# The last layer norm: a quarter of the output is normalised on GpSimd, beside DVE

## The chip, the cores and the metric

The kernel runs on one core of one Trainium2 chip. Its time is the device time of one execution in microseconds. Five engines work in parallel, each through its own queue of instructions, and meet only at semaphores: TensorE (PE), VectorE (DVE), ScalarE (ACT), GpSimd (POOL) and SyncE (SP), which here only issues transfers.

## The reference

A trunk of two post-norm layers over 256 tokens of 1024 channels in float32. The first has two kinds of attention heads and a dense feed-forward; the second has chunked attention and a mixture of eight experts, of which each token takes two. Each sub-layer ends in a layer norm, and the last one's result is the output:

```python
def layer_norm(x, g, b):
    xf = x.astype(jnp.float32)
    mu = jnp.mean(xf, axis=-1, keepdims=True)
    var = jnp.mean(jnp.square(xf - mu), axis=-1, keepdims=True)
    return ((xf - mu) * lax.rsqrt(var + LN_EPS) * g + b).astype(x.dtype)
...
            ffn = moe_swiglu(x, w_router, b_router, w_gate, w_up, w_down)
            x = layer_norm(alpha * x + ffn, odd_ln2_g[i], odd_ln2_b[i])
    return x
```

## The kernel before

The 256 tokens are two tiles of 128 partitions (TT = 2), each 1024 columns wide. Every engine's queue is written out by hand in program order, with waits on counting semaphores; nothing is reordered. Weights stream in from memory; each piece is split into two parts, and three matmuls (L651 to L653) stand for one product. The experts run one after the other over the tokens that picked them. At the end the last expert's output is put back in token order by small matmuls (L985, L987), and DVE's `add_output` (L1867) adds it, weighted, to `y_sum`, 512 columns at a time, with the row sums beside it.

Then comes `norm(3, y_sum, 4)`, the fourth and last layer norm. `y_sum` is in SBUF, as are `norm_gb` (gain in row 0, bias in row 1, both spread over the partitions) and the one-column statistics in `small`: `neg_mean`, `squares`, `std`, `rstd`. For each tile:

- DVE forms `neg_mean` from the sums (`mean`, L1576) and counts up `ln_mean`.
- `centre` (L1539, one DVE operation on 1024 columns) writes (y_sum + neg_mean) * gain into PSUM. It has two tensor inputs in SBUF.
- Beside it ScalarE squares the centred row with a running sum (L1232, `ln_sq_done`) and takes the root (L1235, `ln_std`).
- `scale` takes the reciprocal of the root (L1545, `ln_rstd`) and then twice, for 512 columns each, writes PSUM * rstd + bias back to `y_sum` (L1550, `ln_done`). Its tensor inputs are one in PSUM and one in SBUF.

For this norm DVE's order is: sums and mean of tile 0, `centre(0)`, sums and mean of tile 1, `scale(0)`, `centre(1)`, `scale(1)`. SyncE waits for each 512-column half and stores it (L539): four transfers of 256 KB, and then it waits until all have landed.

GpSimd's last work is to fetch rows of earlier experts' outputs with indirect transfers (L640). `y_tok` is a buffer in SBUF in which ScalarE leaves an expert's output for GpSimd to store; after the second last expert nobody uses it.

Of the kernel before, what the change touches and what calls it, by code (L numbers as in the profile page):

```python
# [23 lines left out]
ALU = mybir.AluOpType  # L24
# [4 lines left out]
D = 1024  # L29
T = 256  # L30
TT = T // P
# [135 lines left out]
def trunk_kernel(nc, x, xT, ln_g, ln_b, w_in, gn_g, w_out, w_gate, w_up, w_down, w_qkv, bias_win,  # L167
                 w_out2, w_router, b_router, e_gate, e_up, e_down, tables, consts, out):
    ctx = ExitStack()
    with ctx:  # L170
        def sem(name):
            return ctx.enter_context(nc.semaphore(name))

        def sb(stack, name, shape, dt=F32):
            return stack.enter_context(nc.sbuf_tensor(name, shape, dt))
# [8 lines left out]
        norm_gb = sb(ctx, "norm_gb", [P, 2, D])  # L184
# [7 lines left out]
        neg_mean, squares, std, rstd = (small[:, n:n + TT] for n in (6, 8, 10, 12))  # L192
        spare = small[:, 14:15]
        shift, part_mean, first_sq, part_var, gap_sq, offset = (halves[:, n, :] for n in range(6))
        squares_before = (0, 2 * TT, 4 * TT, 5 * TT, 6 * TT)
# [49 lines left out]
        y_sum = sb(st, "y_sum", [P, TT, D])  # L245
# [20 lines left out]
        y_tok = sb(st, "y_tok", [P, D])  # L266
# [25 lines left out]
        def bank(n):  # L292
            return ps[:, n, :]
# [12 lines left out]
        def two(v):  # L306

            return v.rearrange("p (b n) -> p b n", b=2)
# [8 lines left out]
        aux_landed = [sem(f"aux_landed{n}") for n in range(8)]  # L317
# [36 lines left out]
        ln_mean = sem("ln_mean")  # L354
        ln_centred = sem("ln_centred")
        ln_rstd = sem("ln_rstd")
# [6 lines left out]
        ln_sq_done = sem("ln_sq_done")  # L363
        ln_std = sem("ln_std")
        ln_done = sem("ln_done")
        x_turned = sem("x_turned")
        ff_silu = sem("ff_silu")
        ff_prod = sem("ff_prod")
# [119 lines left out]
        def _(sp):  # L488
# [45 lines left out]

            for t in range(TT):
                for h in range(2):
                    sp.wait_ge(ln_done, 12 + 2 * t + h + 1)
                    c = slice(h * 512, (h + 1) * 512)
                    sp.dma_start(out[t * P:(t + 1) * P, c], y_sum[:, t, c]).then_inc(stored, 16)  # L539
            sp.wait_ge(stored, 16 * 2 * TT)  # L540
# [3 lines left out]
        def _(pool):  # L544
# [91 lines left out]
            for n in range(2 * TT):  # L636
                t, c = n // 2, n % 2
                if n >= 2:
                    pool.wait_ge(y_merged, n - 1)
                pool.indirect_dma_start(  # L640
                    out=y_row[:, c, :], out_offset=None, in_=y_dram,
                    in_offset=bass.IndirectOffsetOnAxis(ap=row_i[:, c, t:t + 1], axis=0),
                    bounds_check=LAST * P - 1).then_inc(y_row_landed[c], 16)


        @block.tensor
# [767 lines left out]
        def _(dve):  # L1414
# [83 lines left out]
            for step, n in PLAN_0:  # L1498
# [21 lines left out]
                elif step == "sb_scores":  # L1520

                    b0 = 4 + 2 * (n % 2)
                    dve.wait_ge(sb_log, n + 1)
                    if n >= 2:
                        dve.wait_ge(sb_summed, n - 1)
                    dve.scalar_tensor_tensor(out=sb_l[:, n % 2], in0=ps[:, b0:b0 + 2, 0:384], scalar=0.0,
                                             in1=sb_e[:, n % 2], op0=ALU.max, op1=ALU.add).then_inc(sb_softplus, 1)
                elif step == "sb_values":
                    b0 = 4 + 2 * (n % 2)
# [3 lines left out]
            def norm(n, v, b0):  # L1533
# [2 lines left out]

                def centre(t):
                    dve.wait_ge(ln_mean, TT * n + t + 1)
                    dve.scalar_tensor_tensor(out=ps[:, b0 + 2 * t:b0 + 2 * t + 2, :], in0=two(v[:, t, :]),  # L1539
                                             scalar=neg_mean[:, t:t + 1], in1=two(norm_gb[:, 0, :]),  # L1540
                                             op0=ALU.add, op1=ALU.mult).then_inc(ln_centred, 1)

                def scale(t):
                    dve.wait_ge(ln_std, TT * n + t + 1)
                    dve.reciprocal(rstd[:, t:t + 1], std[:, t:t + 1]).then_inc(ln_rstd, 1)  # L1545
                    dve.wait_ge(ln_rstd, TT * n + t + 1)
                    dve.wait_ge(ln_centred, TT * n + t + 1)
                    for h in range(2):
                        c = slice(h * 512, (h + 1) * 512)
                        dve.scalar_tensor_tensor(out=v[:, t, c], in0=bank(b0 + 2 * t + h), scalar=rstd[:, t:t + 1],  # L1550
                                                 in1=norm_gb[:, 1, c], op0=ALU.mult, op1=ALU.add
                                                 ).then_inc(ln_done, 1)
# [40 lines left out]
                for t in range(TT):  # L1593
# [10 lines left out]
                    if t == 0:  # L1604
                        dve.wait_ge(aux_landed[2], 32 * (n + 1))
                        centre(0)
                scale(0)
                centre(1)
                scale(1)

            def split_xT(n, b0):
# [44 lines left out]
            for step, n in PLAN_1:  # L1656
                b0 = 4 + 2 * (n % 2)
                if step == "rest":
                    rest_unit(U_QKV + n)
                elif step == "scores":  # L1660

                    dve.wait_ge(c_scored, n + 1)
                    if n >= 2:
# [3 lines left out]
                                             scalar=HD ** -0.5, in1=bias[:, :, P:T], op0=ALU.mult,  # L1667
                                             op1=ALU.add).then_inc(c_biased, 1)
                    dve.scalar_tensor_tensor(out=c_s[:, n % 2, :, P:P + T], in0=ps[:, b0:b0 + 2, P:P + T],
                                             scalar=HD ** -0.5, in1=bias, op0=ALU.mult,  # L1670
                                             op1=ALU.add).then_inc(c_biased, 1)
# [27 lines left out]
            def step(i, wait=True):  # L1699
# [3 lines left out]
                if wait:  # L1703
# [23 lines left out]
                                          in1=picked[:, :, :].rearrange("p t e -> p (t e)"), op0=ALU.add,  # L1727
                                          op1=ALU.mult))
# [285 lines left out]
```

## Time and profile before

| | us |
|---|---|
| median of 3 runs | 1430.81 |
| lowest and highest of them | 1430.45, 1432.1 |
| the profiled execution's own time | 1430.69 |
| its span, first to last instruction | 1428.9 |

A profile records one execution. The difference of its time and its span, 1.79 us, lies around the span. Times in the rows are counted from the span's start. A row of a timeline has the start, the duration, the engine, the line, the operation, output <- inputs with the shape, and how many it stands for; in brackets how long the engine had been idle before, and what released it. With several instructions in a row the duration is that of all together.

### The profile page before, as it was taken

The numbers are of one execution on the slowest core, as the hardware profiler recorded it, in microseconds if no ns is written. First come the engines' busy times: TensorE is split into PE (matmuls) and PEld (weight loads), VectorE is DVE, ScalarE is ACT, GpSimd is POOL, SyncE is SP. The second block draws the span as 40 slices with busy tenths as digits, with TensorE's granted clock in tenths as the row PEclk, the third lists the DMA queues.
The fourth block names the chain that finished last, engine by engine and source line by source line (L and its number), as shares of the span: only waits on it lengthen the run. The fifth ranks groups of instructions, "written<-read, shape, count | busy, mean of one in ns | idle before, by whom it ended". The sixth has DMA issues, their size and how long they took to land.

```text
span 1428.9 us, 19291 instructions
## 1 busy us (share of the span) xinstructions
PE 1408.6 (99%) x7102; PEld 1182.5 (83%) x7102; DVE 1153.2 (81%) x909; ACT 950.8 (67%) x792; POOL 60.6 (4%) x87
## 2 busy tenths in 40 slices
PE   9999999999999999999999999999999999999996
PEld 7987888889878888888888888888888888888885
DVE  6465777645657899988898898898889889889997
ACT  5376444344655776877777687687777768768774
POOL 0011000000001000000000000000000000001000
PEclk9999999999999999999999999999999999999999
DMA  9932755557334999999999999999999999999992
GB/s 360 333 119 94 230 179 202 180 177 265 136 131 150 330 367 382 355 395 396 346 396 394 356 375 394 396 343 395 397 341 396 394 359 380 395 395 340 395 395 93
DMA packets 197114, 444.98 MB, mean 311 GB/s; under 512 B 7216, under 2 KB 30768, under 8 KB 196800
## 3 DMA queue, kind: packets, MB, share of 16 engines
q1 hardware_dynamic: 191856, 425.22, 81.1%
q0 software_dynamic: 4656, 18.45, 3.4%
q8 instruction: 37, 0.61, 0.2%
q10 hardware_dynamic: 544, 0.52, 0.1%
q14 instruction: 21, 0.17, 0.0%
HBM read 438.41 MB, written 5.77 MB: 311 GB/s over the span
## 4 chain that ended last, share of the span: by engine, by line
PE 93%; DVE 3%; ACT 2%; issue 1%; POOL 0%; DMA 0%; DVEq 0%
PE ps L651 26%; PE ps L653 26%; PE ps L652 26%; PE ps L865 6%; PE ps L867 3%; PE ps L1022 2%; ACT w_hi L1120 1%; DVE w_lo L1418 0%; PE ps L977 0%; PE ps L658 0%; DVE x_tok L1564 0%; PE ps L753 0%; DMA ret_qkT<-xT 0%; PE ps L741 0%; DVE ps L1539 0%
## 5 line engine op out<-in xcount | busy, mean ns | idle before, releaser
L1813 DVE TENSOR_TENSOR w_lo<-raw,w_hi 128x2048 fp32r<-128x2048 f32 x261 | 595.7, 2290 | 85.1 <-ACT w_hi L1318 84.0
L1318 ACT ACTIVATE w_hi<-raw 128x2048 fp32r<-128x2048 f32 x261 | 500.9, 1919 | 168.5 <-PE ps L653 168.5
L651 PE MATMUL ps<-w_hi,g_hi 128*128 128x512 f32 x672 | 266.2, 396 | 0.0
L653 PE MATMUL ps<-w_lo,g_hi 128*128 128x512 f32 x672 | 262.1, 390 | 0.0
L652 PE MATMUL ps<-w_hi,g_lo 128*128 128x512 f32 x672 | 261.8, 390 | 0.0
L1418 DVE TENSOR_TENSOR w_lo<-raw,w_hi 128x2048 fp32r<-128x2048 f32 x67 | 153.3, 2290 | 83.0 <-ACT w_hi L1120 83.0
L1120 ACT ACTIVATE w_hi<-raw 128x2048 fp32r<-128x2048 f32 x67 | 128.3, 1915 | 126.7 <-PE ps L867 67.4
L1813 DVE TENSOR_TENSOR xT_both<-raw,xT_both 128x2048 fp32r<-128x2048 f32 x72 | 164.7, 2288 | 12.5 <-ACT xT_both L1318 12.4
L1318 ACT ACTIVATE xT_both<-raw 128x2048 fp32r<-128x2048 f32 x72 | 138.1, 1918 | 46.9 <-PE ps L653 46.9
L651 PE MATMUL ps<-w_hi,mT_hi 128*128 128x512 f32 x384 | 150.9, 393 | 0.0
L653 PE MATMUL ps<-w_lo,mT_hi 128*128 128x512 f32 x384 | 149.7, 390 | 0.0
L652 PE MATMUL ps<-w_hi,mT_lo 128*128 128x512 f32 x384 | 149.4, 389 | 0.0
L653 PEld LDWEIGHTS ps<-w_lo,g_hi 128*128 128x128 f32 x672 | 126.1, 188 | 26.9
L652 PEld LDWEIGHTS ps<-w_hi,g_lo 128*128 128x128 f32 x672 | 126.3, 188 | 24.9
L651 PEld LDWEIGHTS ps<-w_hi,g_hi 128*128 128x128 f32 x672 | 126.3, 188 | 24.7
L865 PE MATMUL ps<-xT_both,w_hi 128*128 128x512 f32 x352 | 122.1, 394 | 0.7 <-DVE xT_both L1422 0.7
L867 PE MATMUL ps<-xT_both,w_lo 128*128 128x256 f32 x352 | 97.5, 277 | 0.0
L653 PE MATMUL ps<-xT_both,g_hi 128*128 128x512 f32 x224 | 87.2, 389 | 0.0
L651 PE MATMUL ps<-xT_both,g_hi 128*128 128x512 f32 x224 | 87.1, 389 | 0.0
L652 PE MATMUL ps<-xT_both,g_lo 128*128 128x512 f32 x224 | 87.1, 389 | 0.0
L653 PEld LDWEIGHTS ps<-w_lo,mT_hi 128*128 128x128 f32 x384 | 72.1, 188 | 15.3
L652 PEld LDWEIGHTS ps<-w_hi,mT_lo 128*128 128x128 f32 x384 | 72.1, 188 | 14.6
(299 smaller groups left out, 1998.9 us busy)
## 6 DMA issues: line engine op xcount, KB each, us to landing
raw<-e_gate SPq DMA_DIRECT2D x112, 1024.0 KB, 7.9
raw<-e_up SPq DMA_DIRECT2D x112, 1024.0 KB, 8.2
raw<-e_down SPq DMA_DIRECT2D x112, 1024.0 KB, 8.1
raw<-w_qkv SPq DMA_DIRECT2D x12, 1024.0 KB, 5.1
raw<-w_in SPq DMA_DIRECT2D x11, 1024.0 KB, 18.6
raw<-w_gate SPq DMA_DIRECT2D x11, 1024.0 KB, 5.4
raw<-w_up SPq DMA_DIRECT2D x11, 1024.0 KB, 5.1
raw<-w_down SPq DMA_DIRECT2D x11, 1024.0 KB, 4.9
```

The source lines that it names most:

```text
L651: pe.matmul(o, a_hi, b_hi, start=first, stop=False, skip_group_check=True)
L652: pe.matmul(o, a_lo, b_hi, start=False, stop=False, skip_group_check=True)
L653: return pe.matmul(o, a_hi, b_lo, start=False, stop=last, skip_group_check=True)
L865: pe.matmul(o, hi[:, k, w], xT_both[:, k].rearrange("p a t -> p (a t)"), start=k == 0, stop=False, skip_group_check=True)
L867: m = pe.matmul(o[:, 0:T], lo[:, k, w], xT_hi[:, k, :], start=False, stop=k == KC - 1, skip_group_check=True)
L1022: m = pe.transpose(bank(6)[:, c * P:(c + 1) * P], m_h[:, b % 2, c * P:(c + 1) * P], ident)
L1120: act.activation(w_hi[:, u % SPLIT, :], raw[:, u % RAW, :], ACT.Copy).then_inc(hi_ready, 1)
L1318: act.activation(moe_hi(j), raw[:, u % RAW, :], ACT.Copy).then_inc(hi_ready, 1)
L1418: dve.tensor_tensor(w_lo[:, u % SPLIT, :], raw[:, u % RAW, :], w_hi[:, u % SPLIT, :].bitcast(F32), ALU.subtract).then_inc(lo_ready, 1)
L1813: dve.tensor_tensor(moe_lo(j), raw[:, u % RAW, :], moe_hi(j).bitcast(F32), ALU.subtract).then_inc(lo_ready, 1)
```

## The change

In the last norm, tile 1's columns 512 to 1023 leave DVE. `centre(1)` covers columns 0 to 511 only, and `scale(1)` runs for the first half only. GpSimd does the second half in four operations on 512 columns, each waiting for the one before: add `neg_mean`, multiply by the gain, multiply by `rstd`, add the bias. The values between them stay in `y_tok` in SBUF; the last operation writes `y_sum`. SyncE's fourth store waits for a new semaphore, `last_done`.

```diff
@@ SyncE
             for t in range(TT):
                 for h in range(2):
-                    sp.wait_ge(ln_done, 12 + 2 * t + h + 1)
+                    if t == 1 and h == 1:
+                        sp.wait_ge(last_done, 1)
+                    else:
+                        sp.wait_ge(ln_done, 12 + 2 * t + h + 1)
@@ GpSimd, behind the last row fetch
+            half, mid = y_sum[:, 1, 512:D], y_tok[:, 0:512]
+            pool.wait_ge(aux_landed[2], 32 * 4)
+            pool.wait_ge(ln_mean, TT * 4)
+            pool.tensor_scalar(mid, half, neg_mean[:, 1:2], None, ALU.add).then_inc(last_centred, 1)
+            pool.wait_ge(last_centred, 1)
+            pool.tensor_tensor(mid, mid, norm_gb[:, 0, 512:D], ALU.mult).then_inc(last_centred, 1)
+            pool.wait_ge(last_centred, 2)
+            pool.wait_ge(ln_rstd, TT * 4)
+            pool.tensor_scalar(mid, mid, rstd[:, 1:2], None, ALU.mult).then_inc(last_centred, 1)
+            pool.wait_ge(last_centred, 3)
+            pool.wait_ge(ln_sq_done, squares_before[3] + 2)
+            pool.tensor_tensor(half, mid, norm_gb[:, 1, 512:D], ALU.add).then_inc(last_done, 1)
@@ DVE, centre(t)
+                    if n == 3 and t == 1:
+                        dve.scalar_tensor_tensor(out=bank(b0 + 2), in0=v[:, 1, 0:512], scalar=neg_mean[:, 1:2],
+                                                 in1=norm_gb[:, 0, 0:512], op0=ALU.add, op1=ALU.mult
+                                                 ).then_inc(ln_centred, 1)
+                        return
@@ DVE, scale(t)
-                    for h in range(2):
+                    for h in range(1 if n == 3 and t == 1 else 2):
```

On DVE, the last rows of the queue before, from tile 1's mean on (`small` holds all the one-column statistics, `ps` is PSUM; in brackets the semaphores waited for):

```order
L1576 TENSOR_SCALAR small<-small 128x1 [waits y_added]
L1545 RECIPROCAL small<-small 128x1 [waits ln_std]
L1550 SCALAR_TENSOR_TENSOR y_sum<-ps,small,norm_gb 128x512 [waits ln_centred,ln_rstd]
L1550 SCALAR_TENSOR_TENSOR y_sum<-ps,small,norm_gb 128x512
L1539 SCALAR_TENSOR_TENSOR ps<-y_sum,small,norm_gb 128x1024 [waits ln_mean]
L1545 RECIPROCAL small<-small 128x1 [waits ln_std]
L1550 SCALAR_TENSOR_TENSOR y_sum<-ps,small,norm_gb 128x512 [waits ln_centred,ln_rstd]
L1550 SCALAR_TENSOR_TENSOR y_sum<-ps,small,norm_gb 128x512
```

and the same place of the changed kernel, whose lines have other numbers (L1599 is the mean, L1568 the reciprocal, L1573 the scaling, L1558 the new half centring):

```order
L1599 TENSOR_SCALAR small<-small 128x1 [waits y_added]
L1568 RECIPROCAL small<-small 128x1 [waits ln_std]
L1573 SCALAR_TENSOR_TENSOR y_sum<-ps,small,norm_gb 128x512 [waits ln_centred,ln_rstd]
L1573 SCALAR_TENSOR_TENSOR y_sum<-ps,small,norm_gb 128x512
L1558 SCALAR_TENSOR_TENSOR ps<-y_sum,small,norm_gb 128x512 [waits ln_mean]
L1568 RECIPROCAL small<-small 128x1 [waits ln_std]
L1573 SCALAR_TENSOR_TENSOR y_sum<-ps,small,norm_gb 128x512 [waits ln_centred,ln_rstd]
```

The centring has half the columns, one scaling is gone, and the reciprocal of tile 1 still stands behind the centring.

On GpSimd, the end of the changed kernel's queue; before, the row with x2 was its last work:

```order
L645 DMA y_row<-y_dram,row_i 128x1024 [waits y_stored,rows_ready]
L645 DMA y_row<-y_dram,row_i 128x1024
L645 DMA y_row<-y_dram,row_i 128x1024 [waits y_merged] x2
L653 TENSOR_SCALAR y_tok<-y_sum,small 128x512 [waits ln_mean,aux_landed2]
L655 TENSOR_TENSOR y_tok<-y_tok,norm_gb 128x512 [waits last_centred]
L658 TENSOR_SCALAR y_tok<-y_tok,small 128x512 [waits ln_rstd,last_centred]
L661 TENSOR_TENSOR y_sum<-y_tok,norm_gb 128x512 [waits ln_sq_done,last_centred]
```

The four operations stand behind everything else in GpSimd's queue, and the third of them waits for DVE's reciprocal too.

## Rows read from the trace of the kernel before

**Rows 1.** The page: the span, and part 1, each engine's busy time.
```profile
span 1428.9 us, 19291 instructions
PE 1408.6 (99%) x7102; PEld 1182.5 (83%) x7102; DVE 1153.2 (81%) x909; ACT 950.8 (67%) x792; POOL 60.6 (4%) x87
```

**Rows 2.** Busy time by stretch; the last 13.47 us.
```profile
core 0: us, PE busy (x) PEld busy (x) DVE busy (x) ACT busy (x) POOL busy (x), PEclk, DMA share, GB/s
1415.43:1428.90 13.47, 2.27 (x8) 1.35 (x8) 9.93 (x20) 5.64 (x10) 0.00 (x0) 0.78 0.21 79
```

**Rows 3.** Timeline of DVE from tile 1's mean on.
```profile
1422.02 0.21 DVE L1576 TENSOR_SCALAR small<-small 128x1 f32<-128x1 f32 x1
1422.15 0.15 DVE L1545 RECIPROCAL small<-small 128x1 f32<-128x1 f32 x1
1422.34 1.41 DVE L1550 SCALAR_TENSOR_TENSOR y_sum<-ps,small,norm_gb 128x512 f32<-128x512 f32 x2
1423.66 1.28 DVE L1539 SCALAR_TENSOR_TENSOR ps<-y_sum,small,norm_gb 128x1024 f32<-128x1024 f32 x1
1424.86 0.15 DVE L1545 RECIPROCAL small<-small 128x1 f32<-128x1 f32 x1
1425.05 1.41 DVE L1550 SCALAR_TENSOR_TENSOR y_sum<-ps,small,norm_gb 128x512 f32<-128x512 f32 x2
```

**Rows 4.** Timeline of ScalarE, tile 1's squares and root.
```profile
1422.27 1.12 ACT L1232 ACTIVATE ps<-y_sum,small 128x1024 f32<-128x1024 f32 x1 [1.41 <-DVE small L1576]
...
1423.54 0.29 ACT L1235 ACTIVATE small<-small 128x1 f32<-128x1 f32 x1
```

**Rows 5.** SyncE's third and fourth store, and L539's time from issue to landing.
```profile
1425.83 0.33 SPq L539 DMA_DIRECT2D out<-y_sum  x1
...
1426.49 0.33 SPq L539 DMA_DIRECT2D out<-y_sum  x1
...
DMA to landing us min/median/max: 2.0/2.1/2.1
```

**Rows 6.** L1550 by its durations (min/median/max in ns).
```profile
L1550 DVE SCALAR_TENSOR_TENSOR y_sum<-ps,small,norm_gb x4: 741/746/750, 1422.3 to 1425.7; 128x512 f32<-128x512 f32 x4
```

**Rows 7.** Timeline of GpSimd, its last work.
```profile
1371.21 2.31 POOL L640 DMA_INDIRECT y_row<-y_dram,row_i x1 [14.50 <-DVE y_sum L1859]
```

**Rows 8.** Timeline of GpSimd, three pairs of selections in the first layer.
```profile
91.50 1.21 POOL L567 TENSOR_SCALAR_AFFINE_SELECT sb_l<-sb_l 128x256 f32<-128x256 f32 x2 [14.22 <-DVE sb_l L1526]
...
101.08 2.18 POOL L567 TENSOR_SCALAR_AFFINE_SELECT sb_w<-sb_w 128x256 f32<-128x256 f32 x2 [0.75 <-ACT sb_w L1191]
...
112.02 0.77 POOL L567 TENSOR_SCALAR_AFFINE_SELECT sb_l<-sb_l 128x256 f32<-128x256 f32 x2 [7.45 <-DVE sb_l L1526]
```

**Rows 9.** Timeline of DVE at the same places.
```profile
89.02 0.69 DVE L1486 TENSOR_TENSOR rot<-rot,small 128x512 f32<-128x512 f32 x1
...
91.57 0.87 DVE L1486 TENSOR_TENSOR rot<-rot,small 128x512 f32<-128x512 f32 x1
...
100.35 2.29 DVE L1418 TENSOR_TENSOR w_lo<-raw,w_hi 128x2048 fp32r<-128x2048 f32 x1 [0.85 <-ACT w_hi L1120]
...
110.99 0.96 DVE L1526 SCALAR_TENSOR_TENSOR sb_l<-ps,sb_e 128x768 f32<-128x768 f32 x1 [1.91 <-ACT sb_e L1185]
```

**Rows 10.** L567, the selections, by durations, and the instruction ahead of them.
```profile
L567 POOL TENSOR_SCALAR_AFFINE_SELECT ret_s<-ret_s x8: 406/406/407, 52.5 to 76.9; 128x256 f32<-128x256 f32 x8
...
L567 POOLq MODIFY_POOL_CONFIG  x2: 33/35/37, 39.7 to 39.8; - x2
```

**Rows 11.** Timeline of GpSimd between the two layers' last parts.
```profile
446.75 0.97 POOL L597 MEMSET wr_hi<- 128x1024 f32 x1
...
449.22 0.22 POOL L602 MEMSET tri<- 128x128 f32 x1
...
449.52 0.62 POOL L606 TENSOR_SCALAR_AFFINE_SELECT tri<-tri 128x64 f32<-128x64 f32 x1
450.10 0.29 POOL L608 TENSOR_SCALAR_AFFINE_SELECT tri<-tri 128x64 f32<-128x64 f32 x1
```

**Rows 12.** Timeline of DVE at the same place.
```profile
448.71 1.28 DVE L1539 SCALAR_TENSOR_TENSOR ps<-x_tok,small,norm_gb 128x1024 f32<-128x1024 f32 x1
...
450.10 1.41 DVE L1550 SCALAR_TENSOR_TENSOR x_tok<-ps,small,norm_gb 128x512 f32<-128x512 f32 x2
```

More of the change, by code:

```diff
@@ L365, in trunk_kernel @@
         ln_done = sem("ln_done")
+        last_centred = sem("last_centred")
+        last_done = sem("last_done")
         x_turned = sem("x_turned")
```

## The prediction

> **What bounds the kernel now.** I read the page first. TensorE is busy for 1408.6 us of a span of 1428.9 us, DVE for 1153.2 us, GpSimd for 60.6 us [rows 1]. A change that moves a few elementwise operations can therefore only matter where TensorE has nothing left to do. The table by stretches shows where that is: the last 13.47 us, from the first reading of the last product to the end. TensorE does eight small matmuls there, DVE is busy for 9.93 us, GpSimd does nothing at all [rows 2]. Everything the diff touches lies in this stretch, so the whole question is about a few microseconds in 1430.
>
> In the stretch I went through the timelines of DVE, ScalarE and SyncE. DVE forms tile 1's mean at 1422.02 (record 0.21 us, so done at 1422.23), takes tile 0's reciprocal, scales tile 0 in two halves from 1422.34, centres tile 1 over 1024 columns from 1423.66 for 1.28 us, takes tile 1's reciprocal at 1424.86, and scales tile 1 in two halves from 1425.05 to 1426.46 [rows 3]. ScalarE's squares and root for tile 1 are done at 1423.54 + 0.29 = 1423.83 [rows 4], a microsecond before DVE asks for them. So the end is DVE's own queue, not a wait. SyncE issues the third store at 1425.83 and the fourth at 1426.49, 0.03 us after DVE's last record ends; a store lands 2.1 us after its issue, at 1428.6, and 0.3 us later the span ends [rows 5]. The number to follow is the start of the fourth store: 1426.49.
>
> **The change on DVE.** Up to 1423.66 DVE's queue is as before. Then centring covers 512 columns in place of 1024, and the last scaling operation is gone. The 1024-column record has its successor 1.20 us behind it (1423.66 to 1424.86), and the two 512-column scalings of L1550, 1.41 us together at 0.746 us each, start 0.66 us apart [rows 3, 6]. So a half centring costs about 0.67 us and saves 0.53 us; the reciprocal of tile 1 would be written at 1424.33 + 0.15 = 1424.48, and DVE's last half would end at 1424.52 + 0.75 = 1425.27, the third store starting at about 1425.30. Left alone, DVE would release the stores 1.2 us earlier. The fourth store no longer asks DVE, though; it asks GpSimd.
>
> **The change on GpSimd.** GpSimd's last work before is an indirect transfer at 1371.21 [rows 7], so its queue is free and nothing stands behind the four new operations but the end of the program. Each waits for the one ahead of it, the first for tile 1's mean, the third also for tile 1's reciprocal, which stands in DVE's queue behind the half centring. The last also waits for ScalarE's squares (done at 1423.83 at the latest), which costs nothing; if ScalarE were late, this would hold it.
>
> *The wait.* A GpSimd operation that waits for DVE starts 0.07 us after DVE's record ends (110.99 + 0.96 = 111.95, then 112.02) [rows 8, 9]. I take 0.08 us for this and for each wait of GpSimd on itself, which no row shows.
>
> *One input, 512 columns* (operations 1 and 3). No arithmetic tensor operation of GpSimd is in the trace. The nearest rows are the triangular selections, which read and write one tensor: 256 columns in 0.406 us [rows 10] and 64 columns in 0.29 us [rows 11]. Their slope is 0.116 us for 192 columns, which gives 0.406 + 256 x 0.0006 = 0.56 us for 512. A pure write of 1024 columns took 0.97 us and one of 128 columns 0.22 us [rows 11], which gives 0.54 us for 512: the low end. Twice the 256-column record, 0.81 us, is the high end. I take 0.60, near the slope.
>
> *Two inputs, 512 columns* (operations 2 and 4). Low end 0.57 us, if the second input is free (a shade above the slope); high end 1.62 us, twice the high end for one input; I take 1.10 us, nearly twice that value, as if both inputs came one after the other. Only a page has a price for such an operation: the Trainium skill's GPSIMD Engine Reference, Performance versus the Vector engine, has 4497 ns for an addition of 2048 fp32 columns; a quarter of that, called an estimate, is 1.12 us, and would move the sum by 0.04 us. No run here shows it yet.
>
> *The two engines in each other's way.* GpSimd's second operation would run from about 1422.99 to 1424.09, and DVE wants its half centring at 1423.66; both read SBUF, the centring through two inputs (y_sum and norm_gb). The trace shows what such a pair does. The first selection of 64 columns started at 449.52 while DVE ran a full centring (448.71 to 449.99), and took 0.62 us, ending at 450.14; its twin at 450.10 ran beside a scaling, which has one input in PSUM, and took 0.29 us [rows 11, 12]. Two selections of 256 columns, 0.77 us together at 112.02, took 2.18 us at 101.08 behind DVE's 2048-column subtraction from two SBUF inputs, which ended at 102.64 [rows 8, 9]. And the other way: when GpSimd had begun at 91.50, DVE's two-input multiply at 91.57 took 0.87 us, where the same one at 89.02, with GpSimd idle, took 0.69 us [rows 8, 9]. So whichever is later waits about until the other's operation is over, and a DVE operation with a PSUM input is left alone: scaling tile 0 beside operation 1 costs nothing.
> The Trainium skill (SBUF — State Buffer, Who interferes with whom) has this as a rule that speaks against the change: a DVE instruction with two SBUF inputs and a GpSimd instruction that reads SBUF exclude each other, and the second to issue blocks for the whole of the first. By that rule the centring is pushed to 1424.09; without it, it would start at 1423.66. The rows above are of the same sign and size, so the trace agrees.
>
> *The sum.* Mean at 1422.23; operation 1 from 1422.31 to 1422.91; operation 2 from 1422.99 to 1424.09; DVE's half centring held from 1423.66 to 1424.09 (0.43 us); reciprocal written at 1424.09 + 0.67 + 0.15 = 1424.91; operation 3 from 1424.99 to 1425.59; operation 4 from 1425.67 to 1426.77; fourth store at 1426.80. Before it was 1426.49. The end moves by +0.31 us. In the profiled execution: span 1428.9 + 0.3 = 1429.2 us, and with the 1.8 us that lie around the span (1430.69 - 1428.9) 1431.0 us. The median shown is 1430.81, 0.12 us above the profiled execution, so **I predict 1431.1 us**. DVE's own last half ends at 1424.95 + 0.75 = 1425.70, which no store waits for last: what DVE gives up, GpSimd's longer chain takes and a little more.
>
> **Both ends.** Low: 0.54 and 0.57 us. Operation 2 is over at 1423.50, the centring is not touched, the reciprocal is there at 1424.48, operation 3 runs 1424.56 to 1425.10, operation 4 1425.18 to 1425.75, fourth store 1425.78: -0.71 us, 1430.1 us. High: 0.81 and 1.62 us. Operation 2 ends at 1424.82, the reciprocal comes at 1425.64, operation 3 runs 1425.72 to 1426.53, operation 4 1426.61 to 1428.23, fourth store 1428.26: +1.77 us, 1432.6 us. The three runs before lie from 0.4 us below to 1.3 us above their median; I add 0.4 us below and 0.5 us above: 1429.7 to 1433.1.
>
> What a measurement of this kernel can tell from no change is about 0.2%, that is 2.86 us. My forecast and both ends are inside that: the forecast is **no change that can be measured**.
>
> **The rivals.**
> 1. *GpSimd is quick enough and the end comes a little earlier.* With no holding of the centring and my central prices, operation 3 starts at 1424.56 and the fourth store at 1426.37 (-0.12 us, 1430.7 us); with the low prices 1430.1 us. For it: the selections' slope, 0.6 ns a column, is below DVE's own (1.28 us for 1024 columns). Against it: the rows on the two engines' holding, and two SBUF reads through an engine that shows only one-input rows. It decides when operation 2 ends by 1423.66, so at 0.67 us or less. Chance 0.25; within 0.2% either way.
> 2. *The arithmetic operations are far slower on GpSimd than the selections*, and the store of the last quarter waits for a long chain: slower than before. From the forecast another 2.55 us are needed to pass 2.86, so four operations that take 3.4 + 2.55 = 5.95 us together in place of 3.4. At 2 us for each two-input and 1.2 us for each one-input operation the chain ends at: operation 2 1423.59 to 1425.59, reciprocal 1426.41, operation 3 1426.49 to 1427.69, operation 4 1427.77 to 1429.77, +3.31 us, 1434.1 us. For it: GpSimd's indirect transfer record of 2.31 us shows that its software can be slow [rows 7]. Against: every row in which it streams a tensor. Chance 0.04.
> 3. *A first use costs extra.* The four are the program's first arithmetic operations on GpSimd, and they sit on the path that sets the end. If the first of each kind were held by its code coming in, the end would move by that amount. It decides above 2.55 us in all; with 5 us the time is 1436.1 us. Against: the configuration instruction ahead of the selections took 33 to 37 ns, and all eight of the first group took 406 or 407 ns, the very first too [rows 10]; but that configuration was long done when they began, so it could have hidden there. Between the last transfer and the four operations the changed order has no further one. Chance 0.04. The Trainium skill (GPSIMD Engine Reference, Instruction dispatch) has about 6 us for the first call into a freshly loaded kernel, invisible in a profile; by that, as an estimate, 1437 us. No row here shows it.
> 4. *Faster by more than 0.2%.* The fourth store can't start before the third has been issued (1425.30 + 0.33), so at most 0.86 us are to be had. Only chance in the runs could show more: 0.01.
>
> **How the numbers follow.** Forecast 0.66 and rival 1 0.25 are both no change: 0.91. Slower: rivals 2 and 3, 0.08. Faster 0.01. The range 1429.7 to 1433.1 holds the forecast and rival 1 and both ends of the prices, and leaves out rivals 2 and 3.
>
> **What the changed profile would show.** GpSimd: four records behind 1422.3, the two-input ones 1.1 us and the others 0.6 us. DVE: a 512-column centring that is longer than 0.7 us or ends about 1424.8, with the reciprocal near 1424.8 and not 1424.3. The idle time of operation 3 put down to the reciprocal. SyncE: third store about 1425.7, fourth about 1426.8, a gap of 1.1 us where it was 0.66. It is wrong if operation 2 ends before 1423.66, if GpSimd's first start is late by more than 0.2 us, or if the fourth store isn't the last thing on the path.

## The result and the profile after

| | before | changed |
|---|---|---|
| median of 17 runs, us | 1430.81 | 1434.87 |
| lowest and highest, us | 1430.42, 1435.02 | 1433.01, 1436.02 |
| span of the profiled execution, us | 1428.9 | 1433.2 |

The ratio of the changed kernel to the one before is 1.0019, 95% interval 1.0012 to 1.0025: 2.7 us slower, with an interval from 1.7 to 3.6 us. I had predicted 1431.1 us and a range to 1433.1 us. The time lies above the range, and the move, which I had given as +0.3 us that nobody could measure, is a loss clear of noise.

The medians are 4.1 us apart, the ratio says 2.7, and the two spans are 4.3 us apart. Part of that is not the change. The runs of either kernel fall into groups about 2 us apart (before: nine at 1430.4 to 1430.8, six at 1432.1 to 1433.2, two at 1434.6 and 1435.0; changed: six at 1433.0 to 1433.6, eleven at 1434.8 to 1436.0), so the two medians stand in different groups; the lowest of each are 2.6 us apart. And the profiled execution of the changed kernel lost time in the first 36 us, where the program is the same. Timeline of TensorE, the first group of eight small matmuls at L775, before:

```profile
34.12 1.03 PE L775 MATMUL ps<-cst,tokm 128*128 128x128 f32 x8
```

and the same eight in the changed kernel:

```profile
35.76 1.03 PE L793 MATMUL ps<-cst,tokm 128*128 128x128 f32 x8
```

This 1.64 us is still there at tile 1's mean (1422.23 before, 1423.86 after, 1.63 us). Of the experiments' profiles three begin late in the same way (experiments 3, 6 and 9: L775's counterpart starts at 35.80 to 35.85), the others do not (33.9 to 34.3), experiments 5 and 7, which are variants of the changed kernel, among them. What makes an execution begin late, no run shows. So below I measure from the end of tile 1's mean to the end of the span, which leaves the beginning out: **6.67 us before** (1428.9 - 1422.23), **9.34 us in the changed kernel** (1433.2 - 1423.86). The difference, 2.67 us, is the ratio's 2.7 us. Spans are shown to 0.1 us, so all such differences are good to about 0.1 us.

The last stretch of the changed kernel, busy time by engine:

```profile
core 0: us, PE busy (x) PEld busy (x) DVE busy (x) ACT busy (x) POOL busy (x), PEclk, DMA share, GB/s
1416.99:1433.20 16.21, 2.17 (x8) 1.35 (x8) 8.74 (x19) 5.64 (x10) 5.86 (x4) 0.70 0.18 66
```

It is 16.21 us long and was 13.47 [rows 2]. DVE has lost 1.19 us of work, GpSimd has 5.86 us. DVE's timeline, which answers to [rows 3]:

```profile
1423.65 0.21 DVE L1599 TENSOR_SCALAR small<-small 128x1 f32<-128x1 f32 x1
1423.79 0.15 DVE L1568 RECIPROCAL small<-small 128x1 f32<-128x1 f32 x1
1423.97 1.41 DVE L1573 SCALAR_TENSOR_TENSOR y_sum<-ps,small,norm_gb 128x512 f32<-128x512 f32 x2
1425.30 0.75 DVE L1558 SCALAR_TENSOR_TENSOR ps<-y_sum,small,norm_gb 128x512 f32<-128x512 f32 x1
1425.96 0.15 DVE L1568 RECIPROCAL small<-small 128x1 f32<-128x1 f32 x1
1426.15 0.75 DVE L1573 SCALAR_TENSOR_TENSOR y_sum<-ps,small,norm_gb 128x512 f32<-128x512 f32 x1
```

DVE does as was worked out for it alone: the half centring has its successor 0.66 us behind, and the last half ends 3.04 us after the mean, where DVE's end was 4.23 us before. And GpSimd's timeline:

```profile
1424.06 1.58 POOL L653 TENSOR_SCALAR y_tok<-y_sum,small 128x512 f32<-128x512 f32 x1 [49.02 <-DVE small L1599]
1425.71 1.45 POOL L655 TENSOR_TENSOR y_tok<-y_tok,norm_gb 128x512 f32<-128x512 f32 x1
1427.26 1.57 POOL L658 TENSOR_SCALAR y_tok<-y_tok,small 128x512 f32<-128x512 f32 x1
1428.92 1.26 POOL L661 TENSOR_TENSOR y_sum<-y_tok,norm_gb 128x512 f32<-128x512 f32 x1
```

The four run back to back. GpSimd stands idle for only 0.1 us ahead of the third, so DVE's reciprocal (there at 1426.11) was never waited for. The last one ends at 1430.18, 6.32 us after the mean. SyncE issues the fourth store right behind it:

```profile
1430.21 0.33 SPq L544 DMA_DIRECT2D out<-y_sum  x1
```

In [rows 5] that store came 4.26 us after the mean, here 6.35 us: +2.09 us. The other 0.58 us stand behind the store. Before, the span ended 2.41 us after this issue, now 2.99 us. The closing instructions of the program, all at L170, show why; first of the kernel before, with their durations in ns and their starts (all the queues drain, then meet):

```profile
L170 POOLq DRAIN  x1: 10389/10389/10389, 1371.0 to 1371.0; - x1
...
L170 SPq DRAIN  x1: 13/13/13, 1428.7 to 1428.7; - x1
```

and of the changed kernel:

```profile
L170 POOLq DRAIN  x1: 4092/4092/4092, 1428.9 to 1428.9; - x1
...
L170 SPq DRAIN  x1: 13/13/13, 1432.4 to 1432.4; - x1
L170 POOLq EVENT_SEMAPHORE  x2: 17/17/17, 1433.0 to 1433.1; - x2
```

GpSimd's drain used to be over at 1381.4, long before anything ended. Now it ends at 1428.9 + 4.09 = 1433.0, 2.8 us after GpSimd's last operation and 0.6 us after SyncE, which has its last store, is ready. The end waits for it. SyncE's waits say the same (waited for, in total, times, longest): before, its last wait is 0.2 us,

```profile
SPq L170 <- DMA out<-y_sum: 1.7, 1, 1.7
SPq L170 <- PEq L170: 0.2, 1, 0.2
```

and in the changed kernel 0.8 us.

```profile
SPq L170 <- PEq L170: 0.8, 1, 0.8
```

The view puts both down to PE's closing instruction, behind PE's work that was long done; what comes late is GpSimd's drain.

### The profile page after: what moved, and what is told of

Its sections match the earlier page's. It is cut to its first block, busy times and chain, and to the rows that moved or that the text cites. A ratio compares the mean times of both kernels' runs of the same rounds, so it can differ in the third digit from the quotient of the medians.

```text
span 1433.2 us, 19297 instructions
## 1 busy us (share of the span) xinstructions
PE 1410.2 (98%) x7102; PEld 1184.0 (83%) x7102; DVE 1151.8 (80%) x908; ACT 951.2 (66%) x792; POOL 70.0 (5%) x91
## 4 chain that ended last, share of the span: by engine, by line
PE 93%; DVE 3%; ACT 2%; issue 1%; POOL 1%; DMA 0%; POOLq 0%; DVEq 0%
PE ps L669 26%; PE ps L671 26%; PE ps L670 26%; PE ps L883 6%; PE ps L885 3%; PE ps L1040 2%; ACT w_hi L1138 1%; DVE w_lo L1436 0%; PE ps L995 0%; PE ps L676 0%; DVE x_tok L1587 0%; PE ps L771 0%; DMA ret_qkT<-xT 0%; PE ps L759 0%; PE ps L977 0%
```

## The experiments

Experiments 8, 10 and 11 were timed in eleven runs each. The others are one profiled execution each, read from the end of tile 1's mean to the end of the span ("mean to end", 6.67 us in the kernel before, 9.34 us in the changed one). How far this stretch repeats can be read where DVE was left alone and had the old work: SyncE's closing drain starts 6.5 us after the mean in the kernel before and in experiments 1, 2 and 4, within 0.03 us of each other.

**1. The chain beside the old kernel, nobody waiting.** DVE and SyncE are those of before.

```diff
+            half, mid = norm_gb[:, 0, 0:512], y_tok[:, 0:512]
...
+            pool.tensor_tensor(mid, mid, norm_gb[:, 1, 512:D], ALU.add).then_inc(last_done, 1)
```

Between these lines stand the first three operations of the change.

> The kernel before, DVE and SyncE unchanged, with the four GpSimd operations added beside them on other data (inputs from the gain row, results into a scratch buffer that nobody reads); no store waits for GpSimd. I measure from the end of tile 1's mean on DVE to the end of the span: 6.67 us before, 9.34 us in the changed kernel. Theory A (the end is set twice, by the fourth store that waits for the chain, and behind it by GpSimd's closing drain, which ended 2.8 us after its last operation): the stores come when they did before, but the drain still ends 2.8 us after the chain, so about 9.3 us, the whole loss without any store waiting. Theory B (only the store's wait costs, and the drain is a record without effect): 6.7 us. DVE: the full centring takes 1.28 us if a GpSimd tensor_scalar in progress does not hold it, up to 1.6 us if it does.

Timeline of DVE in this kernel, the centring:

```profile
1426.15 1.28 DVE L1554 SCALAR_TENSOR_TENSOR ps<-y_sum,small,norm_gb 128x1024 f32<-128x1024 f32 x1
```

Timeline of GpSimd, the four operations:

```profile
1424.90 1.58 POOL L650 TENSOR_SCALAR y_tok<-norm_gb,small 128x512 f32<-128x512 f32 x1 [48.90 <-DVE small L1591]
1426.57 1.98 POOL L652 TENSOR_TENSOR y_tok<-y_tok,norm_gb 128x512 f32<-128x512 f32 x1
1428.65 1.58 POOL L655 TENSOR_SCALAR y_tok<-y_tok,small 128x512 f32<-128x512 f32 x1
1430.31 1.26 POOL L658 TENSOR_TENSOR y_tok<-y_tok,norm_gb 128x512 f32<-128x512 f32 x1
```

Its closing drains:

```profile
L170 POOLq DRAIN  x1: 4092/4092/4092, 1430.3 to 1430.3; - x1
L170 SPq DRAIN  x1: 13/13/13, 1431.2 to 1431.2; - x1
```

From the mean (end 1424.72) to the end of the span (1434.6) it takes 9.88 us, 3.2 us more than before, though the stores are issued when they always were and SyncE is done at 1431.2. Theory A holds, theory B falls: GpSimd's drain alone is enough for the whole loss, without any store that waits. It is more than the expected 9.3 us because the two-input operation at 1426.57 ran into the full centring and took 1.98 us in place of 1.26.

**2. One late memset.** The kernel before, with one column written by GpSimd behind DVE's last half.

```diff
+            pool.wait_ge(ln_done, 16)
+            pool.memset(y_tok[:, 0:1], 0.0).then_inc(last_done, 1)
```

> The kernel before, with one more GpSimd operation: a memset of one column in a scratch buffer, which waits for DVE's last half. Theory A (the closing drain takes 2.8 us behind whatever GpSimd did last): GpSimd ends at 1426.46 + 0.2 in the old timeline, the drain at 1429.4, mean to end 7.3 us instead of 6.67. Theory A2 (the drain is long because of the arithmetic operations, or because GpSimd had just been busy for 6 us): below 1 us of drain, 6.7 us.

Timeline of GpSimd, the added record:

```profile
1428.84 0.10 POOL L647 MEMSET y_tok<- 128x1 f32 x1 [53.00 <-DVE y_sum L1554]
```

Its drain at the end, and SyncE's:

```profile
L170 POOLq DRAIN  x1: 2905/2905/2905, 1428.8 to 1428.8; - x1
...
L170 SPq DRAIN  x1: 13/13/13, 1431.0 to 1431.0; - x1
```

The mean ends at 1424.55, the span at 1432.0: 7.45 us, +0.78 us for an operation of 0.1 us that no engine waits for. SyncE is ready at 1431.0. The drain ends at 1431.7, again 2.8 us behind the operation. It does so behind every last compute operation of GpSimd in the changed kernel and the eleven experiments; theory A2 falls. (Before, behind an indirect transfer, it ended 7.9 us after the record: 1373.52, then 1381.4.) What the 2.8 us consist of, no run shows.

**3. A wide two-input operation under DVE's centring.** The kernel before, plus:

```diff
+            pool.wait_ge(aux_landed[2], 32 * 4)
+            pool.wait_ge(ln_mean, TT * 4)
+            pool.tensor_tensor(y_tok[:, :], norm_gb[:, 0, :], norm_gb[:, 1, :], ALU.mult).then_inc(last_done, 1)
```

> The kernel before, with one GpSimd tensor_tensor of 1024 columns (gain times bias, into scratch) released by tile 1's mean, so that it is running when DVE's full centring comes 1.44 us later. What the prediction held: DVE's centring is held until it ends. GpSimd would run to about 2.5 us after the mean (twice 1.26), so the centring would take 1.28 + 1.1 = 2.4 us, and the end moves by 1.1 us to 7.8 us from the mean. Rival (DVE's operation is not held by one in progress, it is GpSimd that slows): centring 1.28 us, GpSimd 3.7 us, end 6.7 us.

Timeline of GpSimd:

```profile
1423.94 2.35 POOL L648 TENSOR_TENSOR y_tok<-norm_gb 128x1024 f32<-128x1024 f32 x1 [48.90 <-DVE small L1581]
```

Timeline of DVE, the full centring:

```profile
1425.22 2.16 DVE L1544 SCALAR_TENSOR_TENSOR ps<-y_sum,small,norm_gb 128x1024 f32<-128x1024 f32 x1
```

GpSimd is undisturbed and DVE is held: 2.16 us instead of 1.28. The 0.88 us more would bring its start to 1426.10, 0.19 us before GpSimd's operation ends (1426.29). Mean to end 7.61 us (1423.79 to 1431.4), +0.94. So the mechanism on which my prediction rested exists, and it goes against DVE when GpSimd came first.

**4. A wide one-input operation.** The same place, with `pool.tensor_scalar(y_tok[:, :], norm_gb[:, 0, :], neg_mean[:, 1:2], None, ALU.add)`.

> As the previous one with a GpSimd tensor_scalar of 1024 columns whose scalar is a column of the statistics. If its time goes by the element (1.58 us for 512 columns), 3.1 us; if most of it is a fixed cost of the per-partition scalar, about 2.1 us. DVE's full centring 1.44 us after the mean: in the changed kernel a centring that began 0.34 us before such an operation ended took its undisturbed 0.75 us, so I expect 1.28 us here and an end 6.7 us after the mean; if it is held, up to 3 us and 8.4 us.

Timeline of GpSimd:

```profile
1422.22 2.85 POOL L648 TENSOR_SCALAR y_tok<-norm_gb,small 128x1024 f32<-128x1024 f32 x1 [48.94 <-DVE small L1581]
```

Timeline of DVE, the full centring:

```profile
1423.47 1.28 DVE L1544 SCALAR_TENSOR_TENSOR ps<-y_sum,small,norm_gb 128x1024 f32<-128x1024 f32 x1
```

DVE's centring lies wholly inside GpSimd's record and is not held. The 2.85 us against 1.576 us for 512 columns make 2.49 ns a column and 0.30 us beside: the cost goes by the element. Mean to end 6.66 us (1422.04 to 1428.7), as before: GpSimd's operation ended at 1425.07 and its drain at 1427.9, before SyncE was ready at 1428.5.

**5. Constants as scalars.** The changed kernel with 0.5 in place of the mean and of the reciprocal on GpSimd, so the output's last quarter is not the norm.

```diff
-            pool.tensor_scalar(mid, half, neg_mean[:, 1:2], None, ALU.add).then_inc(last_centred, 1)
+            pool.tensor_scalar(mid, half, 0.5, None, ALU.add).then_inc(last_centred, 1)
...
-            pool.tensor_scalar(mid, mid, rstd[:, 1:2], None, ALU.mult).then_inc(last_centred, 1)
+            pool.tensor_scalar(mid, mid, 0.5, None, ALU.mult).then_inc(last_centred, 1)
```

> The changed kernel, with constants (0.5) in place of the mean and the reciprocal in GpSimd's two tensor_scalar operations, so a quarter of the output is not the norm. If the per-partition scalar from memory is what makes them 1.58 us, they fall to about 0.6 us (the slope of the selections) and the chain ends 1.9 us earlier; if it is the operation itself at about 2.5 ns a column, 1.58 us as before and mean to end 9.3 us.

Timeline of GpSimd, the first three operations:

```profile
1422.54 1.51 POOL L653 TENSOR_SCALAR y_tok<-y_sum 128x512 f32<-128x512 f32 x1 [49.14 <-DVE small L1599]
1424.14 1.52 POOL L655 TENSOR_TENSOR y_tok<-y_tok,norm_gb 128x512 f32<-128x512 f32 x1
1425.74 1.50 POOL L658 TENSOR_SCALAR y_tok<-y_tok 128x512 f32<-128x512 f32 x1
```

1.51 us in place of 1.58. The scalar from memory costs 0.07 us; the rest is the operation. The second began 0.35 us behind DVE's half centring and took 1.52 us, in the changed kernel 0.41 us behind it and 1.45 us: the extra over 1.26 us shrinks with what is left of the centring. Mean to end 9.25 us.

**6. Spread scalars.** The changed kernel, all four operations as tensor_tensor.

```diff
-            pool.tensor_scalar(mid, half, neg_mean[:, 1:2], None, ALU.add).then_inc(last_centred, 1)
+            pool.tensor_tensor(mid, half, neg_mean[:, 1:2].broadcast_to((P, 512)), ALU.add).then_inc(last_centred, 1)
```

(and the third likewise with `rstd`).

> The changed kernel, the two tensor_scalar operations of GpSimd written as tensor_tensor with the statistic's column spread over 512 columns by a step of 0. By the changed kernel's two-input rows 1.26 us each, so the chain is 0.6 us shorter; but the first is now an operation that excludes DVE's two-input centring as the wide one did, and each tensor_tensor that meets it pays: DVE's half centring begins 1.44 us after the mean, about when the first ends, so it or GpSimd's second should be longer by 0.2 to 0.7 us. Mean to end 8.7 to 9.2 us. Rival: a step of 0 costs nothing and only one operand is read, 0.9 us each.

Timeline of GpSimd, the first three operations:

```profile
1424.53 1.04 POOL L653 TENSOR_TENSOR y_tok<-y_sum,small 128x512 f32<-128x512 f32 x1 [49.31 <-DVE small L1599]
1425.64 1.26 POOL L655 TENSOR_TENSOR y_tok<-y_tok,norm_gb 128x512 f32<-128x512 f32 x1
1427.67 1.04 POOL L658 TENSOR_TENSOR y_tok<-y_tok,small 128x512 f32<-128x512 f32 x1 [0.77 <-DVE small L1568]
```

Timeline of DVE, the half centring:

```profile
1425.81 1.66 DVE L1558 SCALAR_TENSOR_TENSOR ps<-y_sum,small,norm_gb 128x512 f32<-128x512 f32 x1
```

On GpSimd adding a column's value is dearer as tensor_scalar (1.58 us) than as an addition of two tensors (1.04 us). With the quicker operations the timeline of my prediction comes true in its form: the second is running when DVE wants its half centring, DVE is held to 0.18 us before it ends (1.66 us instead of 0.75), and GpSimd stands idle for 0.77 us ahead of the third, for the reciprocal. Mean to end 8.73 us (1424.37 to 1433.1): better than 9.34, still far from 6.67.

**7. 128 columns.** The changed kernel; DVE keeps columns 0 to 895 of tile 1 and scales them in two parts of 448, and the last two stores are 448 and 576 columns wide.

```diff
-            half, mid = y_sum[:, 1, 512:D], y_tok[:, 0:512]
+            half, mid = y_sum[:, 1, 896:D], y_tok[:, 0:128]
```

> The changed kernel with GpSimd's part cut to 128 columns of tile 1, DVE keeps 896. From the two sizes seen so far: tensor_scalar 0.30 + 128 x 0.0025 = 0.62 us, tensor_tensor 0.17 + 128 x 0.0021 = 0.44 us. DVE's last half ends 0.27 us earlier than before (4.0 us after the mean, before 4.26), GpSimd ends about 3.9 us after the mean, so the stores alone would give 6.4 us from mean to end. Theory A (GpSimd's closing drain ends 2.8 us after its last operation): 3.9 + 2.8 + 0.2 = 6.9 us, no better than the 6.67 us before. If the operations' cost were fixed and not by the column: GpSimd ends at 5.5 us, 8.5 us.

Timeline of GpSimd, the third and fourth operation:

```profile
1425.64 0.62 POOL L659 TENSOR_SCALAR y_tok<-y_tok,small 128x128 f32<-128x128 f32 x1 [1.48 <-DVE small L1571]
1426.34 0.46 POOL L662 TENSOR_TENSOR y_sum<-y_tok,norm_gb 128x128 f32<-128x128 f32 x1
```

Its closing drain:

```profile
L170 POOLq DRAIN  x1: 3287/3287/3287, 1426.3 to 1426.3; - x1
```

0.62 and 0.46 us: 2.49 ns a column again for tensor_scalar, and about 2.1 ns a column for tensor_tensor (0.46, 1.26, 2.35 us for 128, 512, 1024). DVE's last half ends 3.96 us after the mean (before 4.23), GpSimd's last operation at 3.99. Mean to end is 6.99 us all the same, 0.32 more than before: GpSimd's drain ends at 1429.6, SyncE was ready at 1429.1. In this execution even a small part at this place loses, by the drain alone.

**8. 448 columns of tile 0.** GpSimd's part is moved to tile 0, whose mean comes 3 us earlier; DVE centres and scales 576 columns of it in one operation each, and SyncE stores GpSimd's part last.

```diff
+            half, mid = y_sum[:, 0, 576:D], y_tok[:, 0:448]
...
+                    if n == 3 and t == 0:
+                        dve.scalar_tensor_tensor(out=halved(v[:, 0, 0:576]), in0=ps[:, b0:b0 + 2, 0:288],
```

> GpSimd normalises 448 columns of tile 0 instead of 512 of tile 1: its chain begins three microseconds earlier, behind tile 0's mean, and runs beside DVE's work on tile 1; DVE centres 576 columns of tile 0 in one operation and scales them in one. SyncE stores GpSimd's part last. From tile 0's mean to the end it was 9.65 us before. By the prices seen (tensor_scalar 0.30 + 0.0025 a column = 1.42 us, tensor_tensor 0.17 + 0.0021 a column = 1.12 us) GpSimd ends 5.5 us after tile 0's mean and its drain at 8.3 us; DVE's last half ends at 7.24 - 0.93 = 6.3 us and the stores at 8.7 us. So 8.7 us, 0.9 us less than before: 0.07% of the time, and with the spread of the runs a ratio of 0.9990 to 1.0000. Rival (the holding of two-input operations costs as much as is saved): 9.6 us.

Timeline of GpSimd:

```profile
1419.95 2.03 POOL L653 TENSOR_SCALAR y_tok<-y_sum,small 128x448 f32<-128x448 f32 x1 [46.40 <-DVE small L1607]
1422.06 1.13 POOL L655 TENSOR_TENSOR y_tok<-y_tok,norm_gb 128x448 f32<-128x448 f32 x1
1423.30 2.39 POOL L658 TENSOR_SCALAR y_tok<-y_tok,small 128x448 f32<-128x448 f32 x1
1425.77 1.13 POOL L661 TENSOR_TENSOR y_sum<-y_tok,norm_gb 128x448 f32<-128x448 f32 x1
```

Timeline of DVE, the centrings of tile 0 and of tile 1:

```profile
1419.87 0.83 DVE L1561 SCALAR_TENSOR_TENSOR ps<-y_sum,small,norm_gb 128x576 f32<-128x576 f32 x1
...
1423.12 1.28 DVE L1565 SCALAR_TENSOR_TENSOR ps<-y_sum,small,norm_gb 128x1024 f32<-128x1024 f32 x1
```

The expectation of 8.7 us missed: from tile 0's mean it takes 10.1 us (1419.77 to 1429.9), against 9.65 before, ratio 1.0002 (0.9993 to 1.0011). Both tensor_scalar operations began 0.08 and 0.18 us behind a two-input centring of DVE and took 2.03 and 2.39 us, where 1.42 us was expected for 448 columns. So GpSimd ended 7.1 us after that mean instead of 5.5, and the drain stands behind it. Here the second to come was GpSimd, and it waited.

**9. The one-input operation, begun later.** As 4, released by the first half of tile 0's scaling (`pool.wait_ge(ln_done, 13)`).

> The kernel before with the same extra 1024-column GpSimd tensor_scalar into scratch as in the wide one-input run, but released by the first half of tile 0's scaling, so it begins 0.93 us after tile 1's mean and DVE's full centring comes 0.5 us later, not 1.25 us. Theory C (GpSimd holds the shared reading side only while it takes its input in, early in the operation, at about 0.83 ns a column as the wide memset wrote): input taken in over 0.85 us, DVE's centring held for 0.3 to 0.4 us: 1.6 us. Theory D (a tensor_scalar that began first never holds DVE): 1.28 us. If held for the whole operation: 3.6 us.

Timeline of GpSimd:

```profile
1425.18 2.85 POOL L649 TENSOR_SCALAR y_tok<-norm_gb,small 128x1024 f32<-128x1024 f32 x1 [50.07 <-DVE y_sum L1556]
```

Timeline of DVE, the full centring:

```profile
1425.54 1.83 DVE L1545 SCALAR_TENSOR_TENSOR ps<-y_sum,small,norm_gb 128x1024 f32<-128x1024 f32 x1
```

DVE came 0.36 us behind GpSimd and was held by 0.55 us, to 0.91 us after GpSimd's start; at 1.25 us behind it (experiment 4) it was not held. Theory D falls. The form is that of theory C (1.83 us where it had 1.6): a tensor_scalar keeps DVE's two-input operation out in its first part only, about 0.9 us for 1024 columns, which then would be the taking in of its input; that this is what happens inside is inferred.

**10 and 11. 256 columns of tile 0, kept off tile 1's centring.** Four tensor_tensor operations with spread scalars, the last held back until tile 1's centring is over; in 11 SyncE's third store is GpSimd's part, in 10 its fourth.

```diff
+            half, mid = y_sum[:, 0, 768:D], y_tok[:, 0:256]
...
+            pool.wait_ge(ln_centred, TT * 4)
             pool.tensor_tensor(half, mid, norm_gb[:, 1, 768:D], ALU.add).then_inc(last_done, 1)
```

> GpSimd normalises 256 columns of tile 0 with four tensor_tensor operations (the statistics spread by a step of 0), and the last waits until DVE has finished the two-input centring of tile 1, so that no GpSimd operation meets it. DVE centres 768 columns of tile 0 in one operation and scales them in one. Before, from the end of tile 0's mean to the end: 9.65 us. GpSimd's last operation begins 4.7 us after that mean less 0.27, ends at 5.2, its drain at 8.0; DVE's last half ends at 6.65 us, the stores at 9.1 us. So 9.1 us, 0.5 us less than before, a ratio of 0.9996 that no timing here can tell from 1; the trace should show it. Rival: something holds again and it is 9.65 us or more.

> The kernel with 256 columns of tile 0 on GpSimd, but SyncE stores GpSimd's part third, not last: it is finished at 5.9 us after tile 0's mean, as is DVE's first half of tile 1, while the last half of tile 1 comes at 6.55 us. Before that the fourth store was issued 0.37 us behind the third (1425.54, then 1425.91), so from tile 0's mean to the end I expect 9.44 - 0.37 = 9.1 us, against 9.65 us in the kernel before; GpSimd's drain ends at 8.9 us and doesn't matter. In time that is 0.04%, a ratio of 0.9996, which the timing can't tell from 1. Rival: something else (the closing of the other engines) sets the end, 9.4 us.

Both missed their 9.1 us: from tile 0's mean to the end they take 9.44 us (1418.96 to 1428.4) and 9.42 us (1419.28 to 1428.7), against 9.65 before; ratios 1.0002 (0.9993 to 1.0011) and 0.9994 (0.9985 to 1.0003). Nothing met tile 1's centring, but GpSimd's first operation met tile 0's. Timelines of GpSimd and of DVE in 10:

```profile
1419.11 1.44 POOL L653 TENSOR_TENSOR y_tok<-y_sum,small 128x256 f32<-128x256 f32 x1 [45.88 <-DVE small L1608]
```

```profile
1419.07 1.03 DVE L1562 SCALAR_TENSOR_TENSOR ps<-y_sum,small,norm_gb 128x768 f32<-128x768 f32 x1
```

It took 1.44 us where the third, of the same form, took 0.61; that cost nothing, since the third then waited 0.53 us for the reciprocal all the same. GpSimd's drain was not the last thing in either: it ended at 1427.6 and 1428.0, SyncE was ready at 1428.2 and 1428.5. DVE's last half ends 0.66 us earlier than before, but the stores give part of it back. In 11 two become due within 0.04 us (1425.17, 1425.21) and the last at 1425.83; SyncE issues them at 1425.20, at 1425.60 and, by its timeline, at 1426.07,

```profile
1426.07 0.45 SPq L544 DMA_DIRECT2D out<-y_sum  x1
```

0.24 us after DVE was done instead of 0.03, and from there to the end of the span it takes 2.63 us instead of 2.41. So the new order brought nothing. The trace shows about 0.2 us less in this stretch, which no timing here can tell: no version that beats the kernel before is shown.

## Why the prediction was wrong

Two steps failed: the price of GpSimd's one-input operation (0.60 us taken, 1.58 measured), and the carrying over of the old time behind the fourth store, which left out GpSimd's closing drain (0.58 us). The rest, +0.51, +0.12 and -0.80 us, nearly cancels (below), and the move is +2.7 us instead of +0.3. By the ratio alone that is 1433.5 us, already above my range; the other 1.4 us of the median come from how the runs are spread over their groups. I also took 0.2% for the least that can be told; seventeen runs of each kernel told 0.19%, with an interval 0.13% wide.

*What bounds the end, and DVE's part.* The last stretch holds the whole loss, as far as the runs show: its 2.67 us are the ratio's 2.7. DVE's last half ended 1.19 us earlier, as I had worked out for a DVE that is left alone (3.04 us after the mean); my forecast had it held. The fourth store was the last to be issued, but not the last thing on the path.

*One input, 512 columns.* This step failed most. I took 0.60 us, with 0.81 us as the high end, from the selections' slope [rows 10, 11]; measured 1.58 and 1.57 us, at 2.49 ns a column. Two operations: +1.95 us. That both read one tensor made the selection the nearest row, not a bound: my high end was twice another operation's record of 256 columns. Experiment 5 shows that the per-partition scalar is 0.07 us of it. Why the operation is slower than one that reads two tensors stays open. The Trainium skill (GPSIMD Engine Reference, Engine selection) has one-input operations on GpSimd at roughly line rate; for tensor_scalar the measurement decides otherwise.

*Two inputs.* 1.10 us taken, 1.26 us measured undisturbed, 1.45 us where DVE's centring was in its way: +0.51 us for both, inside the bounds.

*The engines in each other's way.* The mechanism is real (experiments 3, 6, 8, 9 and 10), and here it fell on the other side: with a first operation of 1.58 us the second began 0.41 us behind DVE's centring instead of ahead of it. DVE was not held, GpSimd's second was (0.19 us), and the 0.8 us for which I had the third wait for the reciprocal were not there. That a tensor_scalar lets DVE in after its first part was not in the prediction. DVE's half centring came 1.24 us behind GpSimd's first operation and took its 0.75 us. The Trainium skill (SBUF — State Buffer, Who interferes with whom) has the second to issue blocked for the whole of the first. The tensor_tensor rows agree (DVE held to within 0.2 us of the end of GpSimd's operation); those of tensor_scalar don't: held to 0.91 us of 2.85, and at 1.25 us not at all.

*The sum to the store.* Predicted 4.54 us from the mean to the end of GpSimd's last operation, measured 6.32 us: +1.95 and +0.51 for the operations, +0.12 for a first start 0.20 us behind the mean instead of 0.08, and 0.8 us less for the wait that did not come.

*What stands behind the store.* I carried the old 2.41 us from the fourth store to the end of the span over. A step was missing: GpSimd's drain ends 2.8 us after its last operation, the end waits for it, and it costs 0.58 us in the changed kernel. The prediction named this as a sign of being wrong (the fourth store not the last thing on the path) but had no term for it. I wrote that behind the four operations stood nothing but the end of the program; that was the thing to price. A drain of 10.4 us stood in the trace of before; it was over 47 us before the end and cost nothing there.

*The rivals.* Nearest was rival 2, GpSimd's arithmetic far slower than its selections: four operations of 5.95 us together were its threshold for more than 0.2%, and they took 5.86 us, so by its own words it just missed. I gave it 0.04. Its prices were the wrong way round, 2 us for two inputs and 1.2 for one; measured were 1.26 and 1.58. A one-off cost at first use (rival 3) is not in the trace: in the changed kernel the third operation is as long as the first, and the second's 0.19 us over the fourth go with the centring (experiment 5).

## What to carry to other kernels

Work that is moved to the end of an engine's queue can put that engine's closing drain at the end of the program: look at the drain, not only at who waits for the result. Here it would have cost the whole loss even if no store had waited (experiment 1). A price from another operation of the same engine is no bound: the one-input operation took 2.6 times the value that I read from the selections, and twice my high end. And a half taken from DVE at about 1.3 ns a column per operation (0.66 us for 512), given to an engine that takes 2 to 2.5 ns and needs four operations for two, makes the chain longer; even when it started 3 us earlier, on tile 0 (experiments 8, 10 and 11), no timing showed a gain.

## What the runs showed of the hardware

- GpSimd, float32 in SBUF: tensor_scalar 0.62, 1.58 and 2.85 us for 128, 512 and 1024 columns (1.51 us at 512 with constants); tensor_tensor 0.46, 1.26 and 2.35 us; with one operand spread by a step of 0, 1.04 us at 512.
- GpSimd's closing drain ended 2.8 us after its last compute operation, a memset of one column or a chain of four; behind an indirect transfer 7.9 us.
- A two-input operation of DVE and a tensor_tensor of GpSimd keep each other out, and the later waits to within 0.2 us of the other's end: DVE 2.16 us for 1.28 and 1.66 for 0.75, GpSimd 1.98 for 1.26 and 1.44 for 0.61.
- A tensor_scalar of GpSimd waits for DVE in the same way (448 columns 2.39 us for 1.42 expected), but when it came first, DVE was held only to 0.91 us after its start (1024 columns, 2.85 us), and not at all 1.25 us behind.
- SyncE's stores, when several are due, are issued 0.37 to 0.47 us apart.
